# Reordering both ends of the expert stage, and loading expert weights in 2 MB transfers

### Which function is being tuned?

```python
# x2: 288 x 2048, w1, w3: 32 x 2048 x 512, w2: 32 x 512 x 2048
g_top, g_idx = lax.top_k(softmax(x2 @ w_rg + b_rg), 1)           # 1 of 4 groups
e_top, e_loc = lax.top_k(softmax(logits of that group), 2)       # 2 of its 8 experts
gate = g_top * e_top / sum(e_top)
hdn = silu(xb @ w1[e]) * (xb @ w3[e])                            # per block of tokens of one expert
out = (hdn @ w2[e]) * gate
y = x + segment_sum(out, token)
```

### Which lines change?

1. The weights of an expert come in two transfers of 2 MB per buffer instead of four of 1 MB; SyncE issues one when two quarters are free, and TensorE waits for two quarters at a time.
2. The matmuls for the table of tokens and gates (slots) run in the middle of step 0's head, between w1 and w3.
3. ScalarE instead of VectorE copies the turned hidden values (turned).
4. The fifth add_up pass (sample tokens) runs after turn_hidden of the next step; VectorE does choose after step_tokens.
5. The last step's add_up passes and sums run inside the loop, in the last step that is needed, instead of after it; the last pass for the sample tokens comes third.
6. The prompt rows are stored in four pieces (128 tokens x 1024 columns each) instead of two.

```diff
@@ -326,14 +326,16 @@
 
             def expert(b, e, free):
 
-                for c in range(NCH):
-                    free(c)
+                for c in range(0, NCH, 2):
+                    free(c + 1)
                     if b < 2:
                         src = (w1, w3)[b][bass.ds(e, 1)].rearrange("o (p k) n -> p (o k n)", k=KT)
-                        src = src[:, CK * GC * c:CK * GC * c + CK * GC]
+                        src = src[:, CK * GC * c:CK * GC * c + 2 * CK * GC]
+                        dst = view(wbuf[b], c * CK * GC, 2 * CK * GC)
                     else:
-                        src = w2[bass.ds(e, 1)].rearrange("o (c p) n -> p (o c) n", p=P)[:, c, :]
-                    sp.dma_start(view(wbuf[b], c * CK * GC, CK * GC), src).then_inc(w_in_sem[b][c], 16)
+                        src = w2[bass.ds(e, 1)].rearrange("o (c p) n -> p (o c) n", p=P)[:, c:c + 2, :]
+                        dst = view(wbuf[b], c * CK * GC, 2, D)
+                    sp.dma_start(dst, src).then_inc(w_in_sem[b][c], 16)
 
             for b, done, count in ((2, yh_ps, KT), (0, y_ps, 12), (1, y_ps, KT)):
                 sp.wait_ge(done, count)
@@ -349,10 +351,12 @@
             sp.wait_ge(last_sb, 1)
             for q in range(4):
                 sp.dma_start(y_all[TP:T, 512 * q:512 * q + 512], xd[32 * q:32 * q + 32, 0:512]).then_inc(y_out, 16)
-            for i in range(2):
-                sp.wait_ge(sum_sb, n * 4 + (2 + 2 * i))
-                sp.dma_start(y_all[P * i:P * i + P, :], x3[:, i, :]).then_inc(y_out, 16)
-            sp.wait_ge(y_out, 16 * 6)
+            for q in range(4):
+                i, part_ = q // 2, q % 2
+                sp.wait_ge(sum_sb, n * 4 + (q + 1))
+                sp.dma_start(y_all[P * i:P * i + P, :].rearrange("t (h q c) -> t h q c", h=2, q=2)[:, :, part_, :],
+                             x3[:, i, :].rearrange("t (h q c) -> t h q c", h=2, q=2)[:, :, part_, :]).then_inc(y_out, 16)
+            sp.wait_ge(y_out, 16 * 8)
 
 
         @block.gpsimd
@@ -613,6 +617,10 @@
                 act.activation(ystage[:, 0:512], bk(2, 512), ACT.Copy, scale=gate_of[:, bass.ds(s - 1, 1)]
                                ).then_inc(ye_a, 1)
 
+            def turned(s):
+                act.wait_ge(hT_ps, s)
+                act.activation(hT.rearrange("p j h t -> p (j h t)"), bk(6, 256), ACT.Copy).then_inc(hT_ready, 1)
+
             def swish(s):
                 act.wait_ge(h1_ps, s + 1)
                 act.wait_ge(hg_ready, s + 1)
@@ -625,6 +633,7 @@
             n = step_count(act)
             with act.Fori(1, NSTEP + 1) as s:
                 with act.If(s < n + 1):
+                    turned(s)
                     output(s)
                     with act.If(s < n):
                         swish(s)
@@ -969,7 +978,16 @@
                             ins = pe.matmul(bank[7][32 * q:32 * q + 32, :], chosen[pe_rows, TP:T],
                                             ystage[pe_rows, 512 * part_:512 * part_ + 512], start=False, stop=True,
                                             skip_group_check=True)
-                ins.then_inc(sum_ps if pass_ < 4 else ye_free, 1)
+                ins.then_inc(sum_ps if pass_ < 4 else (ye_free, last_ps)[pass_ - 4], 1)
+
+            def slots():
+                pe.wait_ge(steps_ready, 1)
+                for i, (t0, nt) in enumerate(TILES):
+                    pe.wait_ge(ohs_ready, i + 1)
+                    for c in range(2):
+                        ins = pe.matmul(bk(2, 3 * NSTEP, at=128), ohr[0:nt, 2 * i + c, :], ohs[0:nt, 2 * i + c, :],
+                                        start=(i == 0 and c == 0), stop=(i == 2 and c == 1))
+                ins.then_inc(rows_ps, 1)
 
             def head(s, passes=()):
 
@@ -980,7 +998,8 @@
                     w = view(wbuf[b], 0, KT, GC)
                     pe.wait_ge(hg_ready, s + 1)
                     for c in range(NCH):
-                        pe.wait_ge(w_in_sem[b][c], base + 16 * s)
+                        if c % 2 == 0:
+                            pe.wait_ge(w_in_sem[b][c], base + 16 * s)
                         for k in range(CK * c, CK * c + CK):
                             for half_ in range(2):
                                 ins = pe.matmul(bank[b][BLK * half_:BLK * half_ + BLK, 0:256], xw[:, 2 * (k % 8) + k // 8, :],
@@ -989,6 +1008,8 @@
                         ins.then_inc(w_free[b][c] if c < NCH - 1 else done, 1)
                         if NCH * b + c < len(passes):
                             add_up(s, passes[NCH * b + c])
+                        if isinstance(s, int) and s == 0 and (b, c) == (0, NCH - 1):
+                            slots()
 
             def turn_hidden(s):
                 pe.wait_ge(hg_ready, s + 1)
@@ -1004,7 +1025,8 @@
                 pe.wait_ge(ye_v, s)
                 w = view(wbuf[2], 0, NCH, D)
                 for c in range(NCH):
-                    pe.wait_ge(w_in_sem[2][c], W_BEFORE[2] + 16 * s)
+                    if c % 2 == 0:
+                        pe.wait_ge(w_in_sem[2][c], W_BEFORE[2] + 16 * s)
                     for part_ in range(2):
                         for half_ in range(2):
                             ins = pe.matmul(bank[2 + part_][BLK * half_:BLK * half_ + BLK, :], hT[:, c % 2, c // 2, :],
@@ -1024,36 +1046,26 @@
             pe.wait_ge(ranks_read, 1)
             head(0)
 
-            pe.wait_ge(steps_ready, 1)
-            for i, (t0, nt) in enumerate(TILES):
-                pe.wait_ge(ohs_ready, i + 1)
-                for c in range(2):
-                    ins = pe.matmul(bk(2, 3 * NSTEP, at=128), ohr[0:nt, 2 * i + c, :], ohs[0:nt, 2 * i + c, :],
-                                    start=(i == 0 and c == 0), stop=(i == 2 and c == 1))
-            ins.then_inc(rows_ps, 1)
             turn_hidden(1)
             expert_out(1)
             turn_tokens(1)
-            head(1, range(5))
+            head(1, range(4))
             n = step_count(pe)
             with pe.Fori(2, NSTEP + 1) as s:
                 with pe.If(s < n + 1):
                     with pe.If(s < n):
                         turn_tokens(s)
                     turn_hidden(s)
+                    add_up(s - 1, 4)
                     expert_out(s)
+                    with pe.If(n < s + 1):
+                        add_up(s, 0)
+                        add_up(s, 1)
+                        add_up(s, 5)
+                        add_up(s, 2)
+                        add_up(s, 3)
                     with pe.If(s < n):
-                        head(s, range(5))
-            for pass_ in range(4):
-                add_up(n, pass_)
-                if pass_ == 0:
-                    for h in range(2):
-                        for part_ in range(2):
-                            q = 2 * h + part_
-                            ins = pe.matmul(bank[7][32 * q:32 * q + 32, :], chosen[BLK * h:BLK * h + BLK, TP:T],
-                                            ystage[BLK * h:BLK * h + BLK, 512 * part_:512 * part_ + 512], start=False,
-                                            stop=True, skip_group_check=True)
-                    ins.then_inc(last_ps, 1)
+                        head(s, range(4))
 
 
         @block.vector
@@ -1429,10 +1441,6 @@
             def gated():
                 mul(hg, h1s, bk(1, 256)).then_inc(hg_ready, 1)
 
-            def turned(s):
-                dve.wait_ge(hT_ps, s)
-                dve.tensor_copy(hT.rearrange("p j h t -> p (j h t)"), bk(6, 256)).then_inc(hT_ready, 1)
-
             def output(s):
                 dve.wait_ge(ye_ps, s)
                 dve.wait_ge(ye_free, s)
@@ -1455,12 +1463,11 @@
                         ins = add(x3[:, i, at:at + 512], x3[:, i, at:at + 512], bk((4, 2)[part_] + h, 512))
                     ins.then_inc(sum_sb, 1)
 
+            dve.wait_ge(rows_ready, 1)
+            choose(1)
             dve.wait_ge(h1_sb, 1)
             dve.wait_ge(h3_ps, 1)
             gated()
-            dve.wait_ge(rows_ready, 1)
-            choose(1)
-            turned(1)
             output(1)
             step_tokens(1)
             sums(1)
@@ -1470,17 +1477,15 @@
             n = step_count(dve)
             with dve.Fori(2, NSTEP + 1) as s:
                 with dve.If(s < n + 1):
-                    choose(s)
                     with dve.If(s < n):
                         step_tokens(s)
-                    turned(s)
+                    choose(s)
                     output(s)
+                    sums(s)
                     with dve.If(s < n):
-                        sums(s)
                         dve.wait_ge(h1_sb, s + 1)
                         dve.wait_ge(h3_ps, s + 1)
                         gated()
-            sums(n)
 
 
 NORM_ORDER = [NH, NH + 1] + list(range(NH))
```

### What did one profiled run look like?

The page is one execution under the profiler, slowest core; times in us unless marked ns, Lnnn a source line. Parts: engine busy times, 40 slices in busy tenths (PEclk is TensorE's granted clock), DMA queues, the critical chain, the costliest instruction groups (busy, mean ns, idle before and its releaser), DMA issues.

```text
span 1396.0 us, 21083 instructions
## 1 busy us (share of the span) xinstructions
PE 1311.1 (94%) x8039; PEld 755.5 (54%) x8039; DVE 511.3 (37%) x1156; ACT 139.7 (10%) x274; POOL 132.0 (9%) x225
## 2 busy tenths in 40 slices
PE   6999999999999999999999999999999999899996
PEld 4777787767776544444444444444444444444442
DVE  2223899994125322222222322232322322222232
ACT  1012233003115000000000000000000000000000
POOL 0000019960000000000000000000000000000000
PEclk9999999999999999999999999999999999999998
DMA  9953041263334999999999999999999999999993
GB/s 346 312 205 113 28 182 61 89 236 121 121 148 162 400 394 422 421 421 420 422 421 421 421 421 421 421 421 421 421 420 421 420 421 421 421 420 421 421 421 124
DMA packets 86269, 458.69 MB, mean 329 GB/s; under 512 B 14779, under 2 KB 17301, under 8 KB 37454
## 3 DMA queue, kind: packets, MB, share of 16 engines
q1 hardware_dynamic: 73813, 440.55, 77.3%
q10 hardware_dynamic: 8105, 13.08, 2.7%
q0 software_dynamic: 4320, 4.65, 1.0%
HBM read 464.03 MB, written 8.18 MB: 338 GB/s over the span
## 4 chain that ended last, share of the span: by engine, by line
PE 83%; DMA 8%; DVE 4%; issue 3%; SPq 2%; DVEq 1%; ACT 0%; ACTq 0%
PE bank L986 28%; PE bank L1010 13%; PE bank L695 13%; PE bank L827 9%; PE bank L964 8%; DMA wbuf<-in_w 7%; PE bank L668 3%; PE bank L641 2%; DVE reg L1076 2%; PE bank L969 2%; SPq L336 2%; DVE reg L1434 1%; DMA x_sb<-in_x_prompt 1%; PE bank L913 1%; PE bank L935 0%
## 5 line engine op out<-in xcount | busy, mean ns | idle before, releaser
L986 PE MATMUL bank<-wbuf,reg 128*64 128x256 f32 x3968 | 467.2, 383 | 5.4 <-DMA wbuf<-in_w 3.5
L986 PEld LDWEIGHTS bank<-wbuf,reg 128*64 128x64 f32 x3968 | 273.3, 137 | 255.5 <-issue 122.9
L1010 PE MATMUL bank<-wbuf,reg 128*64 128x512 f32 x992 | 224.4, 605 | 45.5 <-DVE reg L1434 45.3
L1079 DVE TENSOR_TENSOR x_sb<-x_sb,bank 128x512 f32<-128x512 f32 (+1 forms) x260 | 166.8, 684 | 225.3 <-PE bank L964 221.1
L695 PE MATMUL bank<-reg,wbuf 128*128 128x288 f32 x768 | 190.1, 406 | 0.0
L1010 PEld LDWEIGHTS bank<-wbuf,reg 128*64 128x64 f32 x992 | 71.6, 139 | 178.4 <-issue 173.1
L695 PEld LDWEIGHTS bank<-reg,wbuf 128*128 128x128 f32 x768 | 144.4, 190 | 38.2
L964 PE MATMUL bank<-reg 64*128 64x512 f32 x496 | 140.7, 645 | 6.0 <-issue 5.5
L827 PE MATMUL bank<-reg,wbuf 128*128 128x288 f32 x512 | 128.3, 413 | 3.4 <-issue 3.4
L1180 DVE SCALAR_TENSOR_TENSOR reg<-reg,small 128x256 f32<-128x256 f32 x348 | 122.7, 428 | 0.0
L827 PEld LDWEIGHTS bank<-reg,wbuf 128*128 128x128 f32 x512 | 98.8, 194 | 31.3 <-issue 3.7
(11 more groups left out here) (206 smaller groups left out, 533.5 us busy)
## 6 DMA issues: line engine op xcount, KB each, us to landing
wbuf<-in_w SPq DMA_DIRECT2D x372, 1024.0 KB, 19.8
wbuf<-in_w_in SPq DMA_DIRECT2D x28, 1024.0 KB, 11.9
wbuf<-in_w_out SPq DMA_DIRECT2D x16, 1024.0 KB, 10.2
x_sb<-in_x_prompt ACTq DMA_DIRECT2D x4, 1024.0 KB, 6.1
h_rows<-reg ACTq DMA_DIRECT2D x2, 1024.0 KB, 4.3
out<-x_sb SPq DMA_DIRECT2D x2, 1024.0 KB, 4.0
reg<-in_cache_k ACTq DMA_DIRECT2D x1, 1024.0 KB, 14.6
x_sb<-in_cache_v ACTq DMA_DIRECT2D x1, 1024.0 KB, 12.1
```

Of the source, the lines that this page charges most:

```text
L986: ins = pe.matmul(bank[b][BLK * half_:BLK * half_ + BLK, 0:256], xw[:, 2 * (k % 8) + k // 8, :], w[:, k, 256 * half_:256 * half_ + 256], s ...
L1010: ins = pe.matmul(bank[2 + part_][BLK * half_:BLK * half_ + BLK, :], hT[:, c % 2, c // 2, :], w[:, c, 1024 * half_ + 512 * part_:1024 * ha ...
L1079: return dve.tensor_tensor(out, a, b, ALU.add)
```

### How fast was the old version?

| what | value |
|---|---|
| time, median of 3 runs | 1398.91 us (1394.41 to 1400.03) |
| profiled execution, its time | 1399.18 us |
| its span in the trace | 1396.0 us |
| PE (TensorE matmul) busy | 1311.1 us, 94% |
| DVE (VectorE) busy | 511.3 us, 37% |
| DMA queue that brings the weights | 440.55 MB |
| expert weight transfers | 372 of 1024.0 KB, median 19.8 us from issue to landing |

### Faster or slower?

The kernel after takes 1387.08 us (median of 4 runs, 1385.13 to 1389.60) against 1398.63 us before (4 runs).

A forecast was written before the change was run, and what follows sets the result against it. The prediction took the DMA engines to bound the expert stage at 422 GB/s. It summed 1398.9 + 2.5 (start) - 2 (end) = 1399.4, about 1399 us, with no rate gain; the range was 1388 to 1406 us.

The forecast's parts named there:

- The DMA engines bound the expert stage: Expert stage: DMA at share 1.01 and 422 GB/s sets the pace; TensorE's savings per step only lengthen its wait for weights.
- Transfers already fill the engines: Deep in the expert stage: 2 MB transfers were expected to run at the same 422 GB/s, the main uncertainty.
- the term for the rate: Weight loads between 453 and 1375 us: no rate change expected; one per cent would be 9 us of 922 us.
- the strongest way to the other side: Expert stage: larger transfers move 1% more bytes per second, ending it 9 us earlier, about 1390 us; chance 0.27 (faster by over 0.5%).
- The coarser grain: Start: first refill waits about 1.5 us longer, plus about 1 us while little is queued; end: 1.96 us more of w2.
- an earlier step 1: Start of the expert stage: expected to soften the coarser grain's loss of about 1 us there; no size of its own.
- The end gains only 1.5 to 2 us net: Last landing to end: 20.6 us becomes about 19; 4.53 us of issue leaves TensorE's path, less than half reaches the stores.
- Both ends together are worth nothing: Start and end of the stage: loss of 2.5 us against gain of 2, about 1399 us, no change; chance 0.61 within 0.5%.
- softened: Start of the stage: the prediction's word for an earlier step 1 easing the coarser grain's cost of about 1 us.

### Why was the prediction wrong?

**The main cause of the gain is the length of the contiguous runs that the DMA engines move.** A transfer of 2 MB of w1 or w3 has 16 KB per partition in one run, where a transfer of 1 MB has 8 KB. With the runs cut back to 8 KB inside the same 2 MB transfers the kernel took 1396.9 us instead of 1387.1, and the rate deep in the stage went from 425 back to 421 GB/s; with runs of 4 KB it was 412 GB/s and 1413.8 us. A packet of 16 KB took 618 ns on average, two of 8 KB took 2 x 316 = 632. The expert stage moves 382 MB with all DMA engines busy, which at 421 GB/s is 908 us and at 425 GB/s 899 us: 9 us from 1% of rate, and 9.8 were measured. The rest of the change is worth 1.5 us in sum, within the noise (1396.9 us against 1398.4, ratio 0.9987, interval 0.9970 to 1.0003): the reordering made alone gained 5.2 us (1393.1 us), and the coarser grain of 2 MB transfers with the same runs of 8 KB took 3.7 of them back. These terms are differences taken from one run to the next, so it is no test that they add up. A test is the other order: the large transfers alone, without the reordering, gained 6.9 us (1391.5 us). With the 5.2 us of the reordering alone that makes 12.1, and both together gained 11.3 against the same 25 runs of the kernel before.

Point by point:

- *The DMA engines bound the expert stage, and a faster step of TensorE only waits longer.* Right. TensorE's step went from 29.62 to 27.91 us, about 50 us over the stage. Its wait for weights ahead of the w1 and w3 products grew from 3.5 to 43.8 us. With the reordering alone the rate stayed at 421 GB/s, TensorE waited 45.3 us for weights, and the stretch from the first products of the stage to the last landing shrank by 1.4 us only. But it was a near tie: with the large transfers alone TensorE, at its old pace, waited only 1.8 us ahead of the w1 and w3 products.
- *Transfers already fill the engines, so 2 MB run at the same 422 GB/s.* This is the step that failed: the term for the rate was put at nothing, and it was 9.8 us. A busy share of 1.01 says that packets follow each other without a gap; it does not say that every packet carries its bytes at the best rate. The shares were 1.01 at 421 and 1.01 at 425 GB/s. The packet durations could have been asked of the trace before: their medians are 86, 159 and 313 ns for 2, 4 and 8 KB, so they do not quite double with the size. The gain of 1% had been named as the strongest way to the other side, with 9 us and about 1390 us, and that is the case which came. It had been given too small a chance. The Trainium skill, page "DMA: Bandwidth & Descriptors", section "Why small descriptors are slow (HBM only)", gives each packet a fixed overhead of about three cycles of a bus inside the engine. The trace agrees that there is a fixed part: the median packets of 4, 8, 16 and 32 KB took 162, 313, 614 and 1215 ns, which is 12 ns and 1 ns for every 27.25 bytes. The rate rose with it from 4 to 16 KB (412, 421, 425 GB/s) and no further at 32 KB (425 GB/s), where some packets took much longer (mean 1231 ns). An estimate from this fit: without the 12 ns 16 engines would move 436 GB/s; packets of 8 KB bring that down to 419 GB/s, and with two thirds of the bytes in packets of 16 KB it is 425 GB/s. Measured were 421 and 425.
- *The coarser grain costs about 2.5 us at the start, net of an earlier step 1, and 1.96 us at the end.* The terms were of the right order. Between 1 and 2 MB transfers, both with runs of 8 KB and the reordering, it is 3.7 us, of which the profiles show 1.3 us by the last landing and 1.7 us behind it (3.68 against 1.96 us of matmuls). In the kernel after, the part at the end is hardly paid, as w2's second half lands just when the first has been multiplied.
- *The end gains only 1.5 to 2 us net from last landing to end, because ScalarE's skipped steps hold back the stores.* The mechanism was right: ScalarE's last copy waits 4.82 us of issue, and all stores follow it. The stretch went from 20.6 to 19.6 us, where about 19 was expected; behind the last w2 product 18.7 us became 15.9.
- *Both ends together are worth nothing.* The sum had +2.5 us for the start and -2 for the end. In sum that held within the noise: without the longer runs the kernel took 1396.9 us. But its parts were larger and partly others: the benefit of the reordering at the start was only a word ("softened") and no term. With the table of tokens made between w1 and w3, TensorE's gap is gone, and with it a dip of its clock to the 0.50 level between 470 and 475 us: the first w2 product takes 7.11 us instead of 9.85. Of that the profiles show 1.5 us at the last landing, and no run made this step alone.

What stays open: the profiles show 4.2 us of the reordering's 5.2, and the rest is within the scatter of the stages ahead. Which of its parts gain what was not run. Why the rate stops rising at 32 KB is not known either, nor whether the fixed time arises in the DMA engine or in the memory it reads.

### What carries over to other kernels?

A DMA share of 1.0 is a statement on gaps and not on efficiency: before calling a load stage full, compare the duration of a packet per byte across the packet sizes in the same trace, and ask whether the layout allows a longer run. In a stage of 900 us bound by DMA, 1% of rate is worth more than the reordering of both its ends (9.8 against 5.2 us), and the longer run has to be weighed against the grain at which buffers come free: 16 KB won here, 32 KB gave no rate and lost 8.7 us against it. Small transfers on other queues pay too: the gather of tokens took 7.9 us beside packets of 8 KB and 15.0 us beside 32 KB. A gap of TensorE at the start of a stage can cost twice, once as idle time and once as a lower clock just when the queue is thin (here 0.50 after the gap, and 9.85 us for a product of 7.11). And differences taken from one run to the next always add up to the whole; only a run that is not on that path tests them.

### What did the runs show of the hardware that was not expected?

Loads that went to 64 partitions at a time ran at half the rate. With w1 and w3 sent in halves of the partitions, at 16 KB per run, the DMA share stayed full from 600 to 1300 us, but the rate was 222 GB/s instead of 425, the 16 KB packets took 1215 ns (median) instead of 614, and the kernel took 2245 us. The Trainium skill, page "DMA: Bandwidth & Descriptors", sections "Where 436 GB/s comes from" and "The descriptor swizzle", puts the limit in 16 ports into SBUF, and has partitions 0 to 63 reached over the even ports and 64 to 127 over the odd ones. By that rule such a transfer has half of the ports; the doubled packet time agrees with it, though no run here separates ports from another cause. The slowdown did not stay with these transfers: the 8 KB packets of w2, which went to all 128 partitions in the same queue, took 609 ns (median) instead of 313. Had w2, a third of the bytes, kept its full rate, the mean would be about 255 GB/s (an estimate from 2/3 of the bytes at 212 and 1/3 at 425), and not 222.

The loads do not stop at once. In the kernel before the rate fell to 209 GB/s between 1360 and 1370 us and to 62 between 1370 and 1375 us, until the last landing at 1375.3. In the kernel after it was 154 GB/s from 1350 to 1360 us and 44 from 1360 to 1365 us. So some of the DMA engines finish their share of the queue more than 10 us later than others, and the last landing is that of the slowest. The landing signals of the 16 engines for the very last weight transfer show it directly: the last one comes 14.2 us after the first in the kernel before, and 14.9 us in the kernel after.

Small transfers take longer beside long packets. A gather of tokens (h_rows), which another queue brings through the same DMA engines, took from issue to landing (median, 600 to 1300 us) 6.9 us beside weight packets of 4 KB, 7.9 us beside 8 KB, 10.2 us beside 16 KB and 15.0 us beside 32 KB. It is the length of the packets and not that of the transfers: with transfers of 2 MB it was 6.9 us at 4 KB, 8.1 us at 8 KB and 10.2 us at 16 KB, and with 1 MB and 8 KB it was 7.9 us in the kernel before.
